# An encoder layer with 32 experts: other places for the populated experts, other orders around norms and router, more identity products in two waits

## The diff under test

Seven edits. (1) The first piece of slab `xk0` is split after two of the four memory tiles. (2) `norm_apply(3)` comes after the first four low parts of `hT`. (3) TensorE turns tiles 4 and 5 of `h2T` before `router(0)` and `router(1)`, and tiles 6 and 7 before `router(2)`; ScalarE's copies follow. (4) VectorE makes the low part of `h2` for tile 0 before it copies tiles 6 and 7. (5) In the table of places the eight highest ranks stand in pairs (places 8 and 9, 14 and 15, 20 and 21, 26 and 27), no longer with three low ranks between them. (6) 22 identity products instead of 8 before the choice. (7) 34 instead of 20 before the combination at the end.

```diff
...
-            ranks(0, 6, 1, [[1, 6]], 0)
-            for c in range(3):
-                ranks(7 + c, 31, 4, [[3, 6]], 6 + c)
-            for place, rank in ((6, 26), (10, 28), (14, 31), (18, 29), (22, 30), (26, 27), (30, 25), (31, 24)):
-                ranks(place, place + 1, 1, [[1, 1]], rank)
+            ranks(0, 8, 1, [[1, 8]], 0)
+            for place, rank in ((10, 8), (16, 12), (22, 16), (28, 20)):
+                ranks(place, place + 4, 1, [[1, 4]], rank)
+            for place, rank in ((8, 26), (14, 30), (20, 28), (26, 24)):
+                ranks(place, place + 2, 1, [[1, 2]], rank)
             nc.gpsimd.tensor_scalar(place_q, place_q, tile_q, None, ALU.add).then_inc(sort_const_ok, 1)
...
-            def split_hi(name):
+            def split_hi(name, pieces=range(PIECES)):
...
                     act.wait_ge(job_done, LAST[SLABS[i - 2]] + 1)
-                for c in range(PIECES):
+                for c in pieces:
                     if i == 0:
...
-            for i in range(4):
+            for i in range(2):
                 tile_hi("memT", i, memT_hi)
-            split_hi("xk0")
+            split_hi("xk0", range(0, 1))
+            for i in range(2, 4):
+                tile_hi("memT", i, memT_hi)
+            split_hi("xk0", range(1, PIECES))
             for i in my_jobs("xk"):
...
             for i in my_jobs("h2T"):
-                if i == 4:
+                if i == 6:
                     split_h2(1)
...
                     logit_copy(1)
-                if i == 6:
                     split_h2(2)
-                    logit_copy(2)
                 job_copy(job_of("h2T", i), half_tile(h2T, i),
                          PS[:, BANK[job_of("h2T", i)], :].rearrange("p (c s) -> p c s", c=4))
+            logit_copy(2)
             logit_copy(3)
...
-            def split_lo(name):
+            def split_lo(name, pieces=range(PIECES)):
...
                 i = SLABS.index(name)
-                for c in range(PIECES):
+                for c in pieces:
                     dve.wait_ge(hi_ok, PIECES * i + c + 1)
...
-            for i in range(4):
+            for i in range(2):
                 tile_lo("memT", i, memT_hi, memT_lo)
-            split_lo("xk0")
+            split_lo("xk0", range(0, 1))
+            for i in range(2, 4):
+                tile_lo("memT", i, memT_hi, memT_lo)
+            split_lo("xk0", range(1, PIECES))
...
             norm_apply(2)
-            norm_apply(3)
             for j in range(4):
                 tile_lo("hT", j, aT_hi, aT_lo)
+            norm_apply(3)
             split_lo("qa")
...
                         h2_copy(j)
+            def split_h2(t):
+
+                dve.wait_ge(hi2_ok, t + 1)
+                nc.vector.tensor_tensor(h2_lo[:, t, :], H[:, t, :], h2_hi[:, t, :].bitcast(F32), ALU.subtract).then_inc(lo2_ok, 1)
+
+            split_h2(0)
             for i in range(6, 8):
                 h2_copy(i)
-
-            def split_h2(t):
-
-                dve.wait_ge(hi2_ok, t + 1)
-                nc.vector.tensor_tensor(h2_lo[:, t, :], H[:, t, :], h2_hi[:, t, :].bitcast(F32), ALU.subtract).then_inc(lo2_ok, 1)
-
-            for t in range(3):
+            for t in range(1, 3):
                 split_h2(t)
...
             pe.wait_ge(router_in, 64)
+            transpose_h("h2T", 4, 2)
+            transpose_h("h2T", 5, 2)
             router(0)
             router(1)
-            transpose_h("h2T", 4, 2)
-            transpose_h("h2T", 5, 2)
             turn_logits(0)
+            transpose_h("h2T", 6, 2)
+            transpose_h("h2T", 7, 2)
             turn_logits(1)
             router(2)
-            transpose_h("h2T", 6, 2)
-            transpose_h("h2T", 7, 2)
             router(3)
...
             pe.wait_ge(consts_ok, 1)
-            for i in range(8):
+            for i in range(22):
                 nc.tensor.matmul(PS[:, 0, 0:P], ident[:, :], ident[:, :], start=True, stop=True)
...
                                          start=(part == 0), stop=False)
-            for i in range(20):
+            for i in range(34):
                 nc.tensor.matmul(PS[:, 0, 0:P], ident[:, :], ident[:, :], start=True, stop=True)
...
```

More of the change, by code:

```diff
@@ L1204, in _ @@
                         h2_copy(j)
-            for i in range(6, 8):
-                h2_copy(i)
             def split_h2(t):
@@ L1211, in split_h2 @@
                 nc.vector.tensor_tensor(h2_lo[:, t, :], H[:, t, :], h2_hi[:, t, :].bitcast(F32), ALU.subtract).then_inc(lo2_ok, 1)
-            for t in range(3):
+            split_h2(0)
+            for i in range(6, 8):
+                h2_copy(i)
+            for t in range(1, 3):
                 split_h2(t)
```

## The computation

```python
def hierarchical_moe(h, w_group, b_group, w_router, b_router, w_gate, w_up, w_down):
    ...
    g_logits = (xt @ w_group).astype(jnp.float32) + b_group.astype(jnp.float32)
    g_prob = jax.nn.softmax(g_logits, axis=-1)
    _, g_idx = lax.top_k(g_logits, 1)
    ...
    e_sel = jnp.take_along_axis(e_logits, g_idx[:, :, None], axis=1)[:, 0]
    top_v, top_i = lax.top_k(e_sel, TOP_K)
    ...
            hid = jax.nn.silu(xt @ w_gate[g, e]) * (xt @ w_up[g, e])
            y = y + ((gate[:, g, e:e + 1].astype(hid.dtype) * hid) @ w_down[g, e]).astype(jnp.float32)
    ...

def reference(...):
    h = layer_norm(x, ln_in_g, ln_in_b)
    for l in range(DEPTH):
        mix = hybrid_mixer(h, w_in[l], rel_bias, sink_a[l], norm_a_g[l], norm_b_g[l], w_out[l])
        h = layer_norm(ALPHA * h + mix, ln1_g[l], ln1_b[l])
        xa = memory_cross_attention(h, mem, xq[l], xkv[l], xo[l])
        h = layer_norm(ALPHA * h + xa, ln2_g[l], ln2_b[l])
        ff = hierarchical_moe(h, w_group[l], b_group[l], w_router[l], b_router[l],
                              w_gate[l], w_up[l], w_down[l])
        h = layer_norm(ALPHA * h + ff, ln3_g[l], ln3_b[l])
    return h
```

## Baseline

| what | value |
|---|---|
| median of 3 runs | 1006.33 us (1005.96 to 1007.63) |
| profiled execution | 1007.86 us, span 1006.1 us |
| TensorE matmul busy | 955.9 us (95%) |
| VectorE, ScalarE busy | 439.3 us, 271.2 us |
| TensorE in the chain that ended last | 86% |
| DMA rate in the slices of the expert loop | mostly 421 to 423 GB/s; 348 GB/s in the slice from 830 to 855 us |
| one weight transfer of an expert | 1024 KB, 12 for a pair |
| step from one gather to the same gather of the next pair, plain pairs | 28.05 us (514.10 to 542.15) |

### Profiler output for the unedited kernel

How to read it: one execution, slowest core, us unless ns; L and a number is a source line. 1 busy time by engine, 2 the same in 40 slices (tenths; PEclk the granted TensorE clock), 3 DMA queues, 4 the chain that set the end, 5 groups by cost and what they waited for, 6 DMA issues and landing times.

```text
span 1006.1 us, 16045 instructions
## 1 busy us (share of the span) xinstructions
PE 955.9 (95%) x5172; PEld 598.3 (59%) x5173; DVE 439.3 (44%) x1137; ACT 271.2 (27%) x563; POOL 72.8 (7%) x117
## 2 busy tenths in 40 slices
PE   6989999899899998997999999999999999999995
PEld 6778887567688985786444444444444444444452
DVE  3963222666558336376343333332233322333327
ACT  3433222777541233112211111121111121111110
POOL 0100000400002000022010000000000000000001
PEclk9999999999999999998999999999999999999998
DMA  9743222203203211257299999999999998999936
GB/s 342 255 130 139 87 84 83 75 8 109 83 28 109 90 34 79 52 199 321 84 350 423 420 421 421 421 423 421 417 421 422 422 422 348 422 422 422 422 111 233
DMA packets 56336, 255.91 MB, mean 254 GB/s; under 512 B 9377, under 2 KB 11425, under 8 KB 31713
## 3 DMA queue, kind: packets, MB, share of 16 engines
q1 hardware_dynamic: 50464, 248.60, 62.0%
q0 software_dynamic: 2752, 4.20, 1.2%
q10 hardware_dynamic: 3072, 2.46, 0.8%
HBM read 248.89 MB, written 11.34 MB: 259 GB/s over the span
## 4 chain that ended last, share of the span: by engine, by line
PE 86%; DVE 7%; ACT 3%; issue 2%; DMA 1%; SPq 0%; DVEq 0%; ACTq 0%; POOLq 0%
PE PS L1846 23%; PE PS L1856 12%; PE PS L1456 9%; PE PS L1458 9%; PE PS L1457 9%; PE PS L1771 8%; PE PS L1563 2%; PE PS L1785 2%; PE PS L1579 2%; DVE w_lo L970 2%; PE PS L1897 2%; PE PS L1678 1%; PE PS L1446 1%; PE PS L1550 1%; PE PS L1848 1%
## 5 line engine op out<-in xcount | busy, mean ns | idle before, releaser
L1848 PE MATMUL PS<-units,Q 128*64 128x512 f32 x560 | 245.9, 592 | 0.0
L1846 PE MATMUL PS<-units,Q 128*64 128x512 f32 x400 | 175.9, 592 | 0.0
L1856 PE MATMUL PS<-units,Q 128*64 128x512 f32 x280 | 126.5, 596 | 5.9 <-DVE Q L1384 5.9
L1858 PE MATMUL PS<-units,Q 128*64 128x512 f32 x280 | 127.0, 598 | 0.0
L1846 PEld LDWEIGHTS PS<-units,Q 128*64 128x64 f32 x400 | 54.6, 137 | 105.8 <-issue 105.6
L1369 DVE TENSOR_TENSOR Q<-lnB,PS 64x256 f32<-64x256 f32 x70 | 26.8, 422 | 138.8 <-ACT lnB L879 138.7
L879 ACT ACTIVATE lnB<-PS 64x256 f32<-64x256 f32 x70 | 23.1, 382 | 217.5 <-PE PS L1848 217.5
L1856 PEld LDWEIGHTS PS<-units,Q 128*64 128x64 f32 x280 | 35.7, 136 | 68.6 <-issue 66.7
L1848 PEld LDWEIGHTS PS<-units,Q 128*64 128x64 f32 x560 | 76.5, 137 | 0.0
L1456 PE MATMUL PS<-aT_hi,w_hi 128*128 128x512 f32 (+1 forms) x200 | 71.4, 357 | 0.0
L1374 DVE COPY R<-PS 64x512 f32<-64x512 f32 x35 | 24.2, 693 | 107.5 <-PE PS L1858 107.5
(11 more groups left out here) (273 smaller groups left out, 1629.1 us busy)
## 6 DMA issues: line engine op xcount, KB each, us to landing
units<-in_w_up SPq DMA_DIRECT2D x64, 1024.0 KB, 15.8
units<-in_w_down SPq DMA_DIRECT2D x64, 1024.0 KB, 13.7
units<-in_w_gate SPq DMA_DIRECT2D x48, 1024.0 KB, 14.6
H<-in_w_gate SPq DMA_DIRECT2D x16, 1024.0 KB, 15.2
units<-in_w_in SPq DMA_DIRECT2D x4, 2048.0 KB, 8.4
units<-in_xkv SPq DMA_DIRECT2D x3, 2048.0 KB, 14.5
units<-in_w_out SPq DMA_DIRECT2D x2, 2048.0 KB, 7.9
units<-in_xq SPq DMA_DIRECT2D x2, 2048.0 KB, 8.5
```

The costliest lines, as they stand in the source:

```text
L1846: nc.tensor.matmul(PS[0:HALF, s, :], xgT(u)[:, k, slots], gate[:, k, :], start=(k == 0), stop=(k == KC - 1))
L1848: last = nc.tensor.matmul(PS[HALF:P, s, :], xgT(u)[:, k, slots], up_w(u)[:, k, :], start=(k == 0), stop=(k == KC - 1))
L1856: nc.tensor.matmul(PS[0:HALF, 5 + s, :], hidT(u)[:, k, slots], down_w(u)[:, k, 0:512], start=(k == 0), stop=(k == FC - 1))
L1858: last = nc.tensor.matmul(PS[HALF:P, 5 + s, :], hidT(u)[:, k, slots], down_w(u)[:, k, 512:1024], start=(k == 0), stop=(k == FC - 1))
```

## Forecast, written ahead of the run

TensorE was taken to set the pace of the expert loop, waiting for no weights, at 28.05 us a plain pair. The terms summed to 12.6 us, taken as 12.3, giving 994.0 us with a range from 990.5 to 998.5 us.

## Measured

Change in run time: -0.59%.

The changed kernel takes 1001.27 us (median of 5 runs, 1000.01 to 1001.53) against 1006.33 us. The ratio is 0.9941, with a 95% interval from 0.9931 to 0.9952, so 0.5% to 0.7% faster. That is the forecast side, but outside the forecast range of 990.5 to 998.5 us. The profiled execution of the changed kernel (span 998.7 us, 1000.41 us with launch) is one of its faster ones and that of before (span 1006.1 us, 1007.86 us with launch) is slower than all its timed ones, so the two traces differ by 7.4 us and the medians by 5.1 us.

What follows compares the result with a forecast made beforehand.

Steps and rivals of the forecast that it cites:

- The saved gathers: Expert loop: with both wide experts in one pair, one pair's second gathers and second turning go, saving about 5.2 us.
- The lead of the weights lasts: Expert loop: weights stay ahead of TensorE after the wide pair, since seven pairs before it ran without such a wait.
- way to the other side: Expert loop: weights fall behind, the eight pairs after the wide one run dry and lose 14 us, giving about 1008 us.
- The norm behind the tiles: Before the third xv product: of TensorE's 3.19 us wait behind the last norm, about 2.1 us should come back.
- The router: Router: transposes and copies leave the gaps between products, one low part of h2 leaves the logits' path; about 1.8 us.
- The clock of the first gathers: First gathers: 22 identity products fill a wait of nearly 4 us, so the clock holds; about 1.9 us.
- The first slab piece between the memory tiles: Kernel start: TensorE's wait for the first low part, held up by two memory tiles, goes; about 0.7 us.
- The tail: Kernel end: VectorE waits only 0.94 us for the combination, so a fuller clock gives at most 0.9 us.

## Review

### Why the prediction was right in its direction and wrong in its size

The kernel went from 1006.33 to 1001.27 us, where 994.0 us was predicted. The main cause of the gap of 7.3 us is the pairing of the two wide experts (over 64 tokens): it saves TensorE 5.2 us as predicted, but weights come late at the end of the loop and take 3.8 us of it back. With the old table of places and all the other edits the kernel took 1003.26 us, so only 2.0 us of the gain come from the pairing. With the down transfers shortened, which takes the late weights away and leaves TensorE's work as it is, the expert loop took 496.51 us in place of 500.33; with the old table of places the same shortening changed it by only 0.1 us (501.75 to 501.64).

- **The saved gathers: right.** Predicted 5.2 us from a doubled gather of 3.89 us, twice a pair, and one turning. From the last gather ahead of pair 7, the wide one (pairs are counted from 0), to the first gather of pair 12, the loop went from 183.81 to 178.60 us. With short transfers the two tables differ by 5.1 us.
- **The lead of the weights lasts, because seven pairs ran without a wait for them: this step failed.** Twelve transfers of a pair take 29.8 us at 422 GB/s, a plain pair 28.05 us. The time from issue to landing of an up transfer grows by 2.4 us a plain pair, from 9.8 us at the start of the loop to 24.3 us just ahead of the wide pair. 29.8 less 28.05 gives 1.8 us of the 2.4, and the rows written back fit the rest (an estimate from 0.33 MB of them between 825 and 855 us: some 0.7 us a pair at 422 GB/s). A buffer's turn allows an estimated 24.6 us (28.05 less the 3.4 us in which it is read). The trace of before had 23.8 us there, so it already showed how little was left. The seven pairs had used nearly all the lead there was. Two wide experts together then gave TensorE so much work that the transfers ran out of free buffers: 389 and 321 GB/s in two slices, in place of 422, or 25 x (33 + 101) / 422 = 7.9 us of lost transfer time. Two separate wide pairs lost only 25 x (74 + 5) / 422 = 4.7 us (slices of 348 and 417). Eight plain pairs follow; at the end the landing time passes 24.7 us, and TensorE waits in pairs 14 and 15. The forecast had this mechanism as its way to the other side, priced at 14 us as if all eight pairs ran dry, and dropped it; in truth it sets in for the last pairs only. With the wide pair moved three pairs earlier, same work, the time was 1009.94 us, slower than before the change.
- **The norm behind the tiles: the predicted 2.1 us came, and a lower clock took half of it back.** The wait ahead of the third product for the cross-attention's values (xv) fell from 3.19 to 0.67 us, and the fourth product came 2.1 us earlier: 64.3 us (mean of six traces with this edit; 66.4 and 66.6 in the two traces of before). But a wait of 1.9 to 2.0 us now stands ahead of it, and in four of the six traces the granted clock fell to its lower level (1.2 GHz) after it, to 0.79 on average from 62 to 70 us. From the fourth product to the first attention scores those four take 111.5 us; the other two, and both of before, take 109.9 us, so the lower clock costs 1.6 us. By the first scores 1.0 us is left in the mean (175.3 us in the six, 176.3 in the two), and the six spread from 173.5 to 177.0 us. The Trainium skill ("TensorE: Matmul & The Clock Gate", What's actually happening) says that the throttled state is the default and activity lifts it; the traces agree, with 0.66 from 57 to 62 us before, behind the wait of 3.19 us, and 1.00 from 62 to 70 us.
- **The router: right.** Predicted 1.8 us. From the start of the last run of the attention's products to the first gather the two traces of before take 202.3 us (267.76 to 470.06 in one), and the six with this edit 200.4 to 200.6 us (265.14 to 465.68 in one).
- **The clock of the first gathers: right, 1.9 us predicted.** With 22 identity products the clock stays at 1.00 where it was 0.50, and the step from the first gather to the next takes 24.17 us. Before it took 25.96 us in one trace and 26.73 in another.
- **The first slab piece between the memory tiles: no gain shown, predicted 0.7 us.** ScalarE now waits for the piece to land (1.2 to 1.5 us) before it splits the last two tiles, and the first product starts at 12.25 to 12.79 us in five traces; with the tiles first it started at 11.73, 11.80 and 11.98. With the four tiles first again the kernel took 1001.53 us (1000.68 to 1003.21), too near to 1001.27 us to tell.
- **The tail: nothing, predicted up to 0.9 us from a fuller clock with 34 identity products.** From the last eviction to the end it is 32.6 us before and 32.7 after. VectorE's wait of 0.94 us for TensorE went, but the rows from DRAM came 0.6 us later after the last eviction and their second half 0.4 us after VectorE was ready.

Found in the traces: 5.2 - 3.8 from the pairing, 1.0 from the norm, 1.8 from the router, 1.8 to 2.6 from the gathers' clock, together 6.0 to 6.8 us. The ratio's interval holds 4.8 to 6.9 us. Only the table and the slab piece were put back by themselves; the other terms are read from traces. Single executions of one code differ by up to 3 us ahead of the gathers (first gather at 465.68 to 468.73 us in five traces whose code is the same up to there), and stretches at low clock account for most of that: the fourth xv product starts at 63.6 to 65.5 us, earliest where the first products became short earliest; the way to the first scores takes 109.9 or 111.5 us, and from there to the last run of the attention's products it is 89.8 or 89.9 us where the granted clock was 1.00 from 172 to 186 us and 91.3 to 92.9 us where it was 0.76 to 0.88. What stays open is why the clock falls in one execution and holds in another.

### To carry to other kernels

Where transfers need longer than the compute of a plain step (29.8 against 28.05 us here) and only a few heavy steps let them catch up, gathering the heavy steps leaves part of that time unused: here it saved 5.2 us of compute and gave 3.8 us back in waits for weights. Where the gathered step stands matters too: three pairs earlier the loop took 7.8 us longer. Whether the lead lasts is read from the time from issue to landing, step by step, against the time in which a buffer comes round; that no wait has been seen so far says nothing about how much lead is left. A wait that is removed from TensorE is worth its length only if no new wait opens a few products later: here one of 1.9 to 2.0 us did, and in four traces of six a lower clock behind it cost 1.6 us.

### What was not expected of the hardware

TensorE's rise to the full clock at the start came at different moments in the same code: in the five traces with the split piece, products of 256 columns went from 0.41 to 0.28 us at 15.1 to 18.7 us. In the two earliest the granted clock reads 0.53 and 0.50 from 12 to 14 us; the others show no lower level there, so in them the products' length alone shows it. The wait of 1.9 to 2.0 us ahead of the fourth xv product was followed by the lower clock in four traces out of six (0.79 from 62 to 70 us) and by the full clock in the other two (1.00).
